# Expert weights in 2 MB pieces with 16 KB to a partition, and a ring of 11 places

### What is the reference?

```python
h = h + g1 * (mix_x.astype(h.dtype) @ w_out[l])
h = h + g2 * moe(modulate(rmsnorm(h, norm_mlp_w[l]), sh2, sc2), ...)

def expert_block(args):            # inside moe: one block of tokens, one expert
    xblk, e = args
    gu = xblk @ w_gu[e] + b_gu[e]  # w_gu[e] is 1024 x 2048: 8 MB
    gate, up = jnp.split(gu, 2, axis=-1)
    gate = jnp.minimum(gate, SWIGLU_LIMIT)
    up = jnp.clip(up, -SWIGLU_LIMIT, SWIGLU_LIMIT)
    act = (up + 1.0) * gate * jax.nn.sigmoid(SWIGLU_ALPHA * gate)
    return act @ w_down[e] + b_down[e]   # w_down[e] is 1024 x 1024: 4 MB
```

### What was edited?

A piece is now 2 MB with 16 KB to a partition: two neighbouring rows of w_gu (4 pieces an expert) or four neighbouring rows of w_down (2 pieces). The ring has 11 places of 2 MB, the same 22 MB. TensorE waits for and frees pieces of that size. Since a partition now holds rows 2p and 2p+1 of each 256 of w_gu, the tokens' columns, the modulation columns, the router's rows and the order of the hidden values follow; the first stage fills the ring at other points. The core of the diff:

```diff
 # the two layouts and the ring
-GU_CHUNKS = 8
-CHUNKS = GU_CHUNKS + 4
-CHUNK = 2048
+GU_CHUNKS = 4
+CHUNKS = GU_CHUNKS + 2
+CHUNK = 4096
-HOMES = [("W", c) for c in (0, 1, 8, 10)] + [("H", 0), ("H", 1), ("T", 0), ("T", 1)] + [("W", c) for c in (11, 6, 7, 2, 3, 4, 5)] + [("H", 3), ("H", 4), ("H", 5), ("W", 9), ("H", 2), ("R", 0), ("R", 1)]
+HOMES = [("W", 0), ("H", 0), ("T", 0), ("W", 5), ("W", 3), ("W", 1), ("W", 2), ("H", 2), ("W", 4), ("H", 1), ("R", 0)]
...
-        self.gu = a["w_gu"][0].rearrange("e (k p) n -> e k p n", p=P)
-        self.down = a["w_down"][0].rearrange("e (c p k) n -> e c p (k n)", k=2, p=P)
+        self.gu = a["w_gu"][0].rearrange("e (c p s) n -> e c p (s n)", s=2, p=P)
+        self.down = a["w_down"][0].rearrange("e (c p k) n -> e c p (k n)", k=4, p=P)
...
+    def gate_up(self, e, kk):
+        return self.view(e * CHUNKS + kk // 2)[:, kk % 2 * 2 * D:(kk % 2 + 1) * 2 * D].rearrange("p (s n) -> p s n", s=2)
+    def down_row(self, e, kk):
+        return self.view(e * CHUNKS + GU_CHUNKS + kk // 4)[:, kk % 4 * D:(kk % 4 + 1) * D]
...
                 for kk in range(KD):
-                    n = e * CHUNKS + kk
-                    if fresh:
-                        ex.wait(pe, n)
+                    if fresh and kk % 2 == 0:
+                        ex.wait(pe, e * CHUNKS + kk // 2)
                     for j in range(4):
-                        last = pe.matmul(gu_out(j), xs[:, kk, :], quarter(ex.view(n), j), start=kk == 0, stop=False)
-                    last.then_inc(ex.read[kk], 1)
+                        last = pe.matmul(gu_out(j), xs[:, kk, :], quarter(ex.gate_up(e, kk), j), start=kk == 0, stop=False)
+                    if kk % 2 == 1:
+                        last.then_inc(ex.read[kk // 2], 1)
...
-                    if kk % 2 == 1:
-                        last.then_inc(ex.read[GU_CHUNKS + kk // 2], 1)
+                    if kk % 4 == 3:
+                        last.then_inc(ex.read[GU_CHUNKS + kk // 4], 1)
...
-                dve.tensor_tensor(hid[:].rearrange("p (c k x) -> p c x k", c=4, k=2), by_row(up), by_row(sig), ALU.mult).then_inc(hid_ready, 1)
+                dve.tensor_tensor(hid[:].rearrange("p (c k x) -> p c x k", c=2, k=4), by_row(up), by_row(sig), ALU.mult).then_inc(hid_ready, 1)
...
 # the first stage: tokens, modulation columns and router in the new order of rows
+        pair = lambda q: slice((q // 2) * 256 + q % 2, (q // 2) * 256 + 256, 2)
...
-                act.activation(strips[:, i % 2].rearrange("p q k c -> p k q c"), k.h[:, i, :].rearrange("p (k q c) -> p k q c", q=4, c=SUB), ACT.Copy, scale=r_rt[:, i:i + 1]).then_inc(stripped, 1)
+                for s in range(2):
+                    last = act.activation(strips[:, i % 2].rearrange("p q (c s) x -> p q c s x", s=2)[:, :, :, s, :], k.h[:, i, :].rearrange("p (c q x s) -> p q c x s", c=4, q=4, s=2)[:, :, :, :, s], ACT.Copy, scale=r_rt[:, i:i + 1])
+                last.then_inc(stripped, 1)
...
-                        last = pe.transpose(ps[2 + half][:, tile(kk)], k.h[:, i, tile(4 * half + kk)], k.ident[:])
+                        last = pe.transpose(ps[2 + half][:, tile(kk)], k.h[:, i, 512 * half:512 * half + 512][:, pair(kk)], k.ident[:])
...
-            sp.dma_start(wr, a["w_router"][0].rearrange("(k p) e -> p k e", p=P)).then_inc(wr_in, 16)
+            sp.dma_start(wr.rearrange("p (c s) e -> p c (s e)", s=2), a["w_router"][0].rearrange("(c p s) e -> p c (s e)", p=P, s=2)).then_inc(wr_in, 16)
...
 # the first stage: when the ring is filled
             sp.wait_ge(mm, 12)
-            for n in range(0, 2):
-                ex.load(sp, n)
+            ex.load(sp, 0)
             sp.wait_ge(u, NCH - 1)
-            ex.load(sp, 2)
-            sp.wait_ge(sc, TT)
-            ex.load(sp, 3)
             sp.wait_ge(summed, 2 * TT)
-            ex.load(sp, 4)
...
             sp.wait_ge(cold, 12)
-            ex.load(sp, 5)
+            ex.load(sp, 1)
...
-            for n in range(6, 8):
-                ex.load(sp, n)
+            ex.load(sp, 2)
+            sp.wait_ge(sc, TT)
             sp.wait_ge(mixed, TT)
-            ex.load(sp, 8)
+            ex.load(sp, 3)
...
             sp.wait_ge(rounded, 4)
-            for n in range(9, 11):
-                ex.load(sp, n)
+            ex.load(sp, 4)
             store(1)
             store(2)
             sp.wait_ge(omm, 2 * TT)
-            for n in range(11, 17):
-                ex.load(sp, n)
+            ex.load(sp, 5)
+            ex.load(sp, 6)
             sp.wait_ge(lg, TT)
-            ex.load(sp, 17)
+            ex.load(sp, 7)
             store(3)
...
             for b in range(2):
                 sp.wait_ge(xm[b], 16 * TT // 2)
-            ex.load(sp, 18)
+            ex.load(sp, 8)
             sp.wait_ge(idx_ready, 1)
             sp.wait_ge(tab, 1)
-            ex.load(sp, 19)
+            ex.load(sp, 9)
             sp.wait_ge(h_out, 16)
-            ex.load(sp, 20)
-            ex.load(sp, 21)
+            ex.load(sp, 10)
```

More of the change, by code:

```diff
@@ L192, in phase_first @@
         gate_tok = scratch(k, 5, 2048, TT, 512)
-        hT_flat = k.high[:, 3 * CHUNK:6 * CHUNK]
+        hT_flat = k.high[:, 6144:12288]
         hT = hT_flat.rearrange("p (k t) -> p k t", k=KD)
@@ L207, in phase_first @@
         sg = mixtok
-        late = k.high[:, 2 * CHUNK:3 * CHUNK]
+        late = k.high[:, 4096:6144]
         poolT, rT, decay = late.rearrange("p (q t) -> p q t", q=4), moe.parts[:, 1280:1472], sb("decay", [P, 4, NCH])
@@ L214, in phase_first @@
         bcol, bg = sb("b_ada_cols", [P, 48]), k.high[:, 3584:4096]
+        paired = sb("paired_cols", [P, 3, KD])
         sig, narrow = sb("sigmoid_c", [P, 2 * KD]), moe.parts[:, 512:768].rearrange("p (k n) -> p k n", k=KD)
@@ L259, in phase_first @@
         xm = [sem(f"xn_out_{b}") for b in range(2)]
-        h_out = sem("residual_out")
+        h_out, paired_in = sem("residual_out"), sem("paired_cols_in")
         wrd, base_mm, based, tr_x, xev_a, xev_v, lg, lgd, hots, cnt = (sem(n) for n in ("w_router_ready", "base_mm", "base_done", "x_turned", "x_ev_a", "x_ev_v", "lg", "lg_read", "hots", "rank_mm"))
@@ L266, in phase_first @@
         gate = lambda t: ADA_COLUMNS[t] // 2 in (2, 5)
+        paired_tile = lambda t: ADA_COLUMNS[t] // 2 in (3, 4)
+        pair = lambda q: slice((q // 2) * 256 + q % 2, (q // 2) * 256 + 256, 2)
         w_cols = lambda w, c, n: w[0].rearrange("(k p) n -> p k n", p=P)[:, :, c:c + n]
@@ L396, in _ @@
             act.dma_start(k.ident[:], a["const_ident"]).then_inc(c_in, 16)
+            for i, src in enumerate((a["b_ada"][0, 3 * D:4 * D], a["b_ada"][0, 4 * D:5 * D], a["norm_mlp_w"][0])):
+                act.dma_start(paired[:, i, :].rearrange("p (c s) -> p c s", s=2), src.rearrange("(c p s) -> p c s", p=P, s=2)).then_inc(paired_in, 16)
             for name, r in VEC_LIST[2::2]:
@@ L580, in ada @@
                     for q in range(4):
-                        last = pe.matmul(ada_bank(t)[32 * q:32 * q + 32, :], narrow[:, kk, :], slot[ADA_HOME[t]][:, kk, tile(q)], start=kk == 0, stop=kk == KD - 1)
+                        last = pe.matmul(ada_bank(t)[32 * q:32 * q + 32, :], narrow[:, kk, :], slot[ADA_HOME[t]][:, kk, pair(q) if paired_tile(t) else tile(q)], start=kk == 0, stop=kk == KD - 1)
                 last.then_inc(mm, 1)
@@ L907, in col @@
                 src = spread_bank(t)[:, 0:P].rearrange("p (q a r) -> p q a r", q=4, a=2)[:, :, :, 0]
-                bias = bcol[:, which * 8 + half * 4:which * 8 + half * 4 + 4].rearrange("p (q o) -> p q o", o=1).to_broadcast([P, 4, 2])
+                if paired_tile(t):
+                    dve.wait_ge(paired_in, 48)
+                bias = paired[:, which - 3, f] if paired_tile(t) else bcol[:, which * 8 + half * 4:which * 8 + half * 4 + 4]
+                bias = bias.rearrange("p (q o) -> p q o", o=1).to_broadcast([P, 4, 2])
                 dve.tensor_tensor(k.modc[:, i, f, :], src, bias, ALU.add).then_inc(cold, 1)
                 if i in (1, 3):
-                    name = "norm_mix_w" if i == 1 else "norm_mlp_w"
-                    nw = k.vec[:, VEC[name] + half * 4:VEC[name] + half * 4 + 4].rearrange("p (q o) -> p q o", o=1).to_broadcast([P, 4, 2])
+                    nw = k.vec[:, VEC["norm_mix_w"] + half * 4:VEC["norm_mix_w"] + half * 4 + 4] if i == 1 else paired[:, 2, f]
+                    nw = nw.rearrange("p (q o) -> p q o", o=1).to_broadcast([P, 4, 2])
                     dve.wait_ge(cold, t + 1)
@@ L1247, in program @@
             sb = lambda n, s, d=F32: moe.enter_context(nc.sbuf_tensor(n, s, d))
-            k.high = sb("W_high", [P, HIGH_CHUNKS * CHUNK])
+            k.high = sb("W_high", [P, HIGH_SLOTS * CHUNK])
             m = Names()
@@ L1274 @@
 MAX_SUBS = 128
-GU_CHUNKS = 8
-CHUNKS = GU_CHUNKS + 4
-CHUNK = 2048
+GU_CHUNKS = 4
+CHUNKS = GU_CHUNKS + 2
+CHUNK = 4096
 FIRST_LAG = 5
```

(60 more changed lines are left out.)

### Where does the old version spend its time?

How to read it: one execution, slowest core, us unless ns; L and a number is a source line. 1 busy time by engine, 2 the same in 40 slices (tenths; PEclk the granted TensorE clock), 3 DMA queues, 4 the chain that set the end, 5 groups by cost and what they waited for, 6 DMA issues and landing times. The chain is left out here.

```text
span 2183.0 us, 42668 instructions
## 1 busy us (share of the span) xinstructions
PE 1970.5 (90%) x17735; PEld 1045.8 (48%) x17735; DVE 934.4 (43%) x1792; ACT 275.2 (13%) x545; POOL 251.8 (12%) x285
## 2 busy tenths in 40 slices
PE   5889986999789999989898984799998999999998
PEld 3445553444234344434343432444776558885443
DVE  2553453333223333323232324465646465546564
ACT  2221230000000000000000001343233220000000
POOL 2930002111001011101010103000220000000000
PEclk9999997999899999999999997799998899999999
DMA  9476748899999999999999998610101402323441
GB/s 366 156 192 202 272 181 322 364 416 421 423 422 421 422 421 421 423 422 422 422 422 423 421 422 302 216 39 0 40 26 40 164 1 77 111 83 138 180 171 60
DMA packets 137507, 570.09 MB, mean 261 GB/s; under 512 B 19034, under 2 KB 32494, under 8 KB 88114
## 3 DMA queue, kind: packets, MB, share of 16 engines
q1 hardware_dynamic: 114368, 537.38, 62.2%
q0 software_dynamic: 6640, 19.30, 2.4%
q10 hardware_dynamic: 16354, 11.21, 1.6%
HBM read 550.91 MB, written 25.31 MB: 264 GB/s over the span
## 5 line engine op out<-in xcount | busy, mean ns | idle before, releaser
L1411 PE MATMUL ps<-W,x_modulated 128*32 128x512 f32 x2640 | 324.6, 614 | 42.8 <-DMA W<-in_w_gu 32.1
L1556 DVE TENSOR_SCALAR gate<-ps 128x256 f32<-128x256 f32 x77 | 32.7, 425 | 553.2 <-PE ps L1415 553.2
L1411 PEld LDWEIGHTS ps<-W,x_modulated 128*32 128x32 f32 x2640 | 90.5, 111 | 231.8 <-issue 156.3
L1411 PE MATMUL ps<-W_high,x_modulated 128*32 128x512 f32 x1376 | 174.5, 614 | 18.9 <-DMA W_high<-in_w_gu 16.2
L1427 PE MATMUL ps<-W,hidden_turned 128*32 128x256 f32 x2736 | 162.3, 380 | 0.0
L1500 ACT ACTIVATE sig<-gate 128x256 f32<-128x256 f32 x81 | 33.8, 417 | 947.1 <-DVE gate L1556 900.9
L1923 PE MATMUL ps<-turned_rows,W 128*128 128x512 f32 x336 | 148.0, 599 | 2.5 <-PEq L131 2.2
L1427 PEld LDWEIGHTS ps<-W,hidden_turned 128*32 128x32 f32 x2736 | 101.1, 110 | 60.2 <-issue 16.9
L1381 POOL COPY rows_idx<-slot_rows 128x1 int32 (+1 forms) x83 | 23.0, 277 | 835.6 <-DVE x_turned L1541 825.4
L2972 PE MATMUL ps<-turned_rows,W 128*128 128x256 f32 x512 | 116.4, 380 | 2.3 <-PE ps L2972 1.8
L3129 PE MATMUL ps<-W,mix_room 128*128 128x512 f32 x256 | 115.2, 593 | 1.7 <-PEq L2278 1.5
(11 more groups left out here) (583 smaller groups left out, 2700.3 us busy)
## 6 DMA issues: line engine op xcount, KB each, us to landing
W<-in_w_gu SPq DMA_DIRECT2D x139, 1024.0 KB, 27.7
W<-in_w_down SPq DMA_DIRECT2D x71, 1024.0 KB, 25.9
W_high<-in_w_gu SPq DMA_DIRECT2D x69, 1024.0 KB, 27.4
W_high<-in_w_down SPq DMA_DIRECT2D x35, 1024.0 KB, 27.8
W<-in_mlp_w SPq DMA_DIRECT2D x32, 1024.0 KB, 6.0
W<-in_w_ada SPq DMA_DIRECT2D x12, 2048.0 KB, 8.9
turned_rows<-in_w_gu SPq DMA_DIRECT2D x24, 1024.0 KB
h<-in_w_gu SPq DMA_DIRECT2D x24, 1024.0 KB
```

The lines of the kernel that those rows point to most:

```text
L1411: last = pe.matmul(gu_out(j), xs[:, kk, :], quarter(ex.view(n), j), start=kk == 0, stop=False)
L1556: dve.tensor_scalar(gate[:], gu_bank[:, 0:256], SWIGLU_LIMIT, None, ALU.min).then_inc(gated, 1)
```

### What were the times without the change?

| what | before |
|---|---|
| time, median of 3 runs | 2186.62 us |
| profiled execution, span | 2183.0 us |
| TensorE busy | 1970.5 us (90%) |
| VectorE busy | 934.4 us (43%) |
| moved by DMA | 570.09 MB, mean 261 GB/s |
| expert stage: first and last matmul | about 359 and 1335 us |
| loads of w_gu and w_down | 1024 KB each, 27.7 and 25.9 us to landing (into W) |

### What was predicted before the run?

The prediction took the DMA engines to bound the kernel from about 400 to 1330 us. A gain of 11 us against losses of 4 us gave -7 us, so 2179.5 us, range 2168 to 2191.

### What happened to the run time?

Run time went up by 0.66%.

The changed kernel takes 2201.47 us (median of 4 runs, 2198.5 to 2202.74) against 2186.7 us before (4 runs): ratio 1.0066, 95% interval 1.0055 to 1.0078. The profiled execution has a span of 2196.7 us, against 2183.0.

What follows compares the result with a forecast made beforehand.

Steps and rivals of the forecast that it cites:

- a cheaper megabyte shortens the stage almost one for one: Expert stage, about 400 to 1330 us: cheaper DMA megabytes save nearly equal time until 52.5 us of weight waits are used up.
- The gain in rate: Weights' stream of the expert stage: half as many packets make each megabyte cheaper, taken as 11 us saved.
- an upper bound from 17 ns of fixed cost a packet: Weights' stream: 61 packets fewer a MB save at most 1.0 engine-us, 2.7%, 24 us of the stage.
- The losses, put at 4 us: Start and end of the expert stage and the first stage: costs of coarser places and strided copies, +4 us together.
- later releases of the coarser places at the start: Start of the experts, where TensorE sets the pace: first releases one or two matmul rows later lose some 2 to 3 us.
- 1 us of matmuls behind the last piece: End of the expert stage: the last 2 MB piece leaves about 1 us more of matmuls after it.
- 1 us of slower first stage: First stage: two-part strip copies and strided reads add perhaps 1 us.
- The way to the other side: Expert stage: 16 KB packets cost the same per byte, later releases leave 6 to 8 us gaps; about 2193 us, slower 0.18.

### Why was the prediction wrong?

The prediction was 2179.5 us, faster, in a range of 2168 to 2191; the measured time is 2201.5 us, 0.66% slower. **The main cause: the packets of 16 KB (a packet is the row of one partition, moved by one DMA engine) hold up the small stores of the results.** Each DMA engine lets one packet of a store through per packet of weights. A packet of weights now takes 616 ns instead of 311, and so the 12 store packets of an engine take 7.9 us instead of 4.2, and the store lands 12.0 us after its issue instead of 8.1. The results have a single buffer, which was needed again after 10.1 us. So VectorE waited for the store 65 times and TensorE behind it 41 times (65.7 us), while TensorE's waits for weights fell only from 56.0 to 14.7 us, and the expert stage went from 982 to 1002 us. With the weights loaded in packets of 8 KB again, and all the rest of the change kept, the kernel took 2184.28 us, ratio 0.9991 (0.9979 to 1.0002) to the one before.

**The step that failed: "a cheaper megabyte shortens the stage almost one for one".** The prediction read TensorE's waits for weights (52.5 us) as time to be won, and treated the stream of weights as alone on the DMA engines. The stores of the results share them, and the prediction's sum has no term for their latency. In the kernel before, VectorE waited for a store once, 4.0 us, so nothing pointed at it. But there were only 10.1 - 8.1 = 2.0 us of slack per sub-block, and the change took 3.9. The numbers lay in the trace before: a store's packets, one in turn with each packet of weights, and the period of the sub-blocks.

**The gain in rate was right in kind and somewhat over-sized.** The prediction took 11 us, somewhat under half of an upper bound from 17 ns of fixed cost a packet. It gave no reason for that share, so the nearness is in part luck. Measured, two 8 KB packets take 621.8 ns and one of 16 KB 616.2 ns: 5.6 ns saved, and for 24,576 packets fewer on 16 engines that is 8.6 us. The rate rose from 422 to 426 GB/s. With only a quarter of the results stored in both kernels a gain came through: 2192.09 against 2199.78 us, 7.7 us faster. Some 2.7 us of it may be the rest of the change and not the packets.

**The losses, put at 4 us: later releases of the coarser places at the start, 1 us of matmuls behind the last piece, and 1 us of slower first stage.** No such loss shows in the time. With 8 KB packets and all the rest of the change kept, the kernel's ratio to the one before, 0.9991 (0.9979 to 1.0002), means 4.6 us faster to 0.4 us slower. Its profiled expert stage was 985.7 us against 982.0, but only because the first matmul came 3.7 us earlier (349.4 against 353.1 us); the last one ended at 1335.1 us in both. Whether the coarser places cost anything inside the stage stays open. For the earlier start there is a reason that is only argued: the last store of tokens, on which the experts' first gather waits, stands behind 6 MB of weights loads and not 7 MB, and the load that SyncE issues after that wait went out at 332.3 us in the changed kernel instead of 336.5. Part of it may be scatter: the kernel with one store transfer, whose first stage is the changed one, began its experts at 352.1 us.

**The way to the other side** was named as 16 KB packets that bring nothing, with later releases, 2193 us, and slower got a chance of 0.18. Both halves were wrong: the packets brought their rate, and the releases were not the loss. That the kernel did get slower bears out the chance but not its reason. Neither the range nor any of the ways that were named had the mechanism.

### What carries over to other kernels?

Before making the packets of a bulk stream larger, list every small transfer that shares its engines and some engine waits for, and compare its time to landing with the time until its buffer is needed again. Each of its packets on an engine will wait for one bulk packet, so the train is (packets on the busiest engine) x (bulk packet + small packet). To this comes the time from the issue to the first packet, here under 4 us. An engine that doesn't wait for a store in the profile may have little slack; read the slack, not the absence of the wait. If the train is too long, keep the bulk packets small, which brought the time back here, or give the buffer that it empties a second place, which no run here tried. Before merging small transfers, count the packets on the busiest engine: here one transfer for four put 33 on an engine where 12 had been, and the kernel took 203 us more.

### What did the runs show of the hardware?

- Two queues on one DMA engine took turns packet by packet: with 16 KB packets of weights (616 ns) a 1 KB store packet came each 0.65 us on its engine. In the kernel that stored a sub-block's results by one transfer (132 packets on 4 engines), the store took 1.7 to 1.8 us from first to last packet where no weights flowed, against over 19 us in the full stream. The Trainium skill, "DMA: Bandwidth & Descriptors", section "Queues, rings and completion order", says that an engine goes round its queues but drains a whole packet of some 9 to 17 descriptors from one before it switches. Here a turn was one row of 1 KB against one row of 16 KB: the going round agrees with the trace, the length of a turn doesn't, and the measurement decides.
- One store transfer whose destination had the dimensions 4 x 32 x 256 ran on 4 engines, with 32 rows each, and the kernel took 2404.57 us. The same page of the Trainium skill, section "Why a DMA increments its semaphore by 16 and not by 1", says that the number of engines is the largest up to 16 that divides the slowest dimension of both sides. The 4 engines seen, and the 16 of a transfer of 32 rows to 32 rows (64 completions for four of them), agree with that.
- A packet's cost beyond its bytes was small: 310.9 ns for 8 KB and 616.2 ns for 16 KB, 5.6 ns saved for two merged into one, 0.9% of the rate.
- Under a full stream the first packet of a store started at most about 3.9 us after its issue (median, transfers of 32 rows), whether the stream's packets were of 8 or of 16 KB; the packets' clock isn't tied to the instructions' closely enough to say by how much less. So packet size stretched the train and not the time ahead of it.
